# Identity products on TensorE ahead of the turned input, and the meta rows turned later

## The edit

TensorE's stream gets 16 products of the identity by itself, written to a PSUM bank that nothing reads, between its wait for the first constant and its wait for the norm parameters. The meta rows go from the third place of the order to the last, and TensorE turns them behind the first half of the first projection. VectorE's order of scaling and taking is rearranged to fit.

```diff
-        ORDER1 = (0, 1, NT, 2, 3)
+        ORDER1 = (0, 1, 2, 3, NT)
...
                 if i == NT - 1:
                     pe.wait_ge(sem("prm_ready"), 1)
-                    pe.wait_ge(sem("xT_taken"), 3)
+                if i == NT:
+                    pe.wait_ge(sem("xT_taken"), NT)
...
             pe.wait_ge(sem("const_ready"), 1)
+            for _ in range(16):
+                pe.matmul(PS[:, 5, 0:P], ident, ident, start=True, stop=True)
             pe.wait_ge(sem("norm1_loaded"), 16)
             pe.transpose(PS[:, 7, PB:PB + 8], prow[R_N1:R_N1 + 8, 2, :], ident[0:8, 0:8]).then_inc(sem("prm_turned"), 1)
-            for pos in range(NT + 1):
+            for pos in range(NT):
                 turn_x(pos)
...
             for hf in range(2):
-                pe.wait_ge(sem("xT_taken"), 4 + hf)
+                pe.wait_ge(sem("xT_taken"), 3 + 2 * hf)
                 pe.wait_ge(sem("xT_taken_act"), 3 + hf)
                 for k in range(KT):
                     t = pe.matmul(PS[:, b + hf, 0:HALF], ring[0][:, k, 0:P], hnT[:, k, HALF * hf:HALF * hf + HALF],
                                   start=(k == 0), stop=(k == KT - 1))
+                if hf == 0:
+                    turn_x(NT)
...
             scales(1)
-            mean_square(3)
             scales(2)
             take_x(0)
+            mean_square(3)
+            take_x(1)
             scales(3)
             mean_square(4)
-            take_x(1)
+            take_x(2)
             scales(4)
-            take_x(2)
             take_x(3)
             take_x(4)
```

## What the kernel has to compute

```python
def rmsnorm(x, g):
    xf = x.astype(jnp.float32)
    y = xf * lax.rsqrt(jnp.mean(xf * xf, axis=-1, keepdims=True) + EPS)
    return (y * g.astype(jnp.float32)).astype(x.dtype)
...
h = jnp.concatenate([jnp.broadcast_to(meta[None].astype(x.dtype), (B, N_META, D_MODEL)), x], axis=1)
hn = rmsnorm(h, norm1_g[i])
proj = hn @ w_in[i]          # (528 x 1024) @ (1024 x 7184)
q, k, v, og, dlow, glu, gates = jnp.split(proj, IN_OFFSETS, axis=-1)
...                          # gated linear attention, causal convolution, gates, w_out
h = h + hier_moe(rmsnorm(h, norm2_g[i]), ...)   # 64 experts, top 2 of one group
```

## Baseline

| what | value |
|---|---|
| time, median of 3 | 1657.66 us (1653.58 to 1658.02) |
| the profiled execution | 1654.16 us |
| its span | 1652.4 us |
| TensorE busy | 1422.1 us, 86% |
| VectorE busy | 509.0 us, 31% |
| ScalarE busy | 171.6 us, 10% |
| GpSimd busy | 310.6 us, 19% |
| chain that ended last | DMA 47%, PE 46% |

### Its profile

One profiled execution on the slowest core, in us unless ns is written; L12 is line 12 of the kernel. 1 busy time (PEld: TensorE's weight loads), 2 busy tenths in 40 slices (PEclk: granted clock), 3 DMA queues, 4 the chain that ended last, 5 costly groups with the idle time before them and its releaser, 6 DMA issues.

```text
span 1652.4 us, 18352 instructions
## 1 busy us (share of the span) xinstructions
PE 1422.1 (86%) x7904; PEld 819.8 (50%) x7904; DVE 509.0 (31%) x869; ACT 171.6 (10%) x314; POOL 310.6 (19%) x260
## 2 busy tenths in 40 slices
PE   8999999999999996799978777877777787788786
PEld 7887544455555444455444444444444444444442
DVE  2789993445542214411111111111111111101113
ACT  3003213211110000000000000000000000000001
POOL 2587203433330000111100000000000001000000
PEclk9999999899999998799999999999999999999999
DMA  6214221111113634699999999999999999999974
GB/s 214 85 69 154 70 83 51 51 51 52 51 51 105 237 163 178 258 424 424 425 425 424 425 424 424 425 425 426 425 426 424 424 425 425 426 425 425 424 319 180
DMA packets 68992, 468.55 MB, mean 284 GB/s; under 512 B 14995, under 2 KB 23495, under 8 KB 44335
## 3 DMA queue, kind: packets, MB, share of 16 engines
q1 hardware_dynamic: 58751, 456.89, 67.1%
q0 software_dynamic: 10144, 10.47, 1.8%
q10 hardware_dynamic: 16, 0.00, 0.0%
HBM read 467.37 MB, written 24.64 MB: 298 GB/s over the span
## 4 chain that ended last, share of the span: by engine, by line
DMA 47%; PE 46%; POOL 3%; DVE 2%; issue 1%; ACT 0%; POOLq 0%; SPq 0%; DVEq 0%; ACTq 0%
DMA arena<-w_ed 20%; DMA arena<-w_eg 14%; PE PS L608 14%; DMA arena<-w_eu 12%; PE PS L797 7%; PE PS L542 6%; PE PS L812 3%; PE PS L625 3%; PE PS L737 3%; POOL arena L1121 2%; PE PS L668 2%; PE PS L518 1%; PE PS L701 1%; DMA arena<-hn_rows,idx_pair 1%; PE PS L695 0%
## 5 line engine op out<-in xcount | busy, mean ns | idle before, releaser
L797 PE MATMUL PS<-arena 128*64 128x256 f32 x4096 | 496.9, 393 | 101.2 <-DMA arena<-w_eg 80.8
L797 PEld LDWEIGHTS PS<-arena 128*64 128x64 f32 x4096 | 302.5, 136 | 297.9 <-issue 133.7
L812 PE MATMUL PS<-arena 128*64 128x512 f32 x1024 | 234.8, 599 | 66.9 <-DMA arena<-w_ed 66.9
L608 PE MATMUL PS<-arena 128*128 128x512 f32 x576 | 255.1, 599 | 0.7 <-ACT arena L938 0.7
L1672 DVE COPY arena<-PS 128x256 f32<-128x256 f32 x64 | 27.1, 424 | 551.2 <-PE PS L806 551.2
L1195 POOL DMA_INDIRECT y_rows<-arena,to_rows x62 | 61.9, 999 | 689.6 <-ACT arena L1052 681.1
L812 PEld LDWEIGHTS PS<-arena 128*64 128x64 f32 x1024 | 79.9, 137 | 193.8 <-issue 191.1
L608 PEld LDWEIGHTS PS<-arena 128*128 128x128 f32 x576 | 109.3, 193 | 132.4 <-issue 130.4
L1324 DVE SCALAR_TENSOR_TENSOR arena<-arena 128x512 f32<-128x512 f32 x240 | 169.0, 782 | 0.0
L542 PE MATMUL PS<-arena 128*128 128x264 f32 x608 | 136.1, 387 | 1.2 <-ACTq L954 1.2
L542 PEld LDWEIGHTS PS<-arena 128*128 128x128 f32 x608 | 115.3, 190 | 21.7 <-ACTq L954 1.6
(11 more groups left out here) (220 smaller groups left out, 889.1 us busy)
## 6 DMA issues: line engine op xcount, KB each, us to landing
arena<-w_eg SPq DMA_DIRECT2D x64, 2048.0 KB, 47.5
arena<-w_eu SPq DMA_DIRECT2D x64, 2048.0 KB, 46.9
arena<-w_ed SPq DMA_DIRECT2D x64, 2048.0 KB, 47.1
arena<-w_in SPq DMA_DIRECT2D x10, 2048.0 KB, 7.9
arena<-w_in SPq DMA_DIRECT2D x8, 1024.0 KB, 9.7
y_rows<-arena SPq DMA_DIRECT2D x8, 512.0 KB, 12.1
arena<-w_pw SPq DMA_DIRECT2D x2, 2048.0 KB, 8.4
arena<-w_out SPq DMA_DIRECT2D x2, 2048.0 KB, 17.5
```

The lines of the kernel that those rows point to most:

```text
L608: t = pe.matmul(PS[:, b, :], w[:, k, P * c:P * c + P], moving[:, k, 0:T], start=(k == 0), stop=(k == KT - 1))
L797: t = pe.matmul(PS[CAP * g:CAP * g + CAP, bank, 256 * a:256 * a + 256], xv[:, k, col0:col0 + CAP], w[:, k, g], start=(k == 0), stop=(k == ...
L812: t = pe.matmul(PS[CAP * g:CAP * g + CAP, 6 + e, :], hT[e][:, j % 2, j // 2, :], w[:, j, 512 * g:512 * g + 512], start=(j == 0), stop=(j = ...
```

## On the chip

Change in run time: +0.28%.

The changed kernel takes 1661.03 us (median of 11 runs, 1658.65 to 1663.0) against 1656.38 us of the kernel before (11 runs, 1653.58 to 1660.29). The ratio is 1.0028, 95% interval 1.0018 to 1.0037: 4.65 us slower.

A forecast was written before the change was run, and what follows sets the result against it. TensorE was taken to bound the opening stretch. A later start of 6.5 us, less 2.6 saved on the turns, plus half a microsecond for moving meta, was summed to a 4.3 us loss: 1661 us, range 1656.5 to 1667.

The forecast's parts named there:

- No idle time to fill: Before the parameter transpose: products wait for all five constants, start near 5.8 us and end near 12.4, without idle time to fill.
- The chain behind the products: Before the first turn: parameter transpose, copy, mean square, power and scaling follow the products, putting the first turn near 14.1 us.
- The sum to the end of the first projection: Opening to first projection: first half starts at 21.6 us instead of 19.77, end near 31.2 against 26.9.
- When the clock rises: TensorE's first matmuls: low level first, full level 5.8 us after work began, so about 11.6 us with the products.
- The strongest rival: Opening: products raise the clock three microseconds in, turns start by 11.5 us, time stays at 1657; no separate chance given.
- The meta rows cost half a microsecond: First projection: turning meta between its halves adds half a microsecond, including VectorE's copy of 0.3 us and some 0.2 hand-over.
- Nothing behind absorbs it: After the first projection: TensorE goes on without waits and its buffer use releases expert loads, so the shift reaches the end.

## Review

### Why the prediction was right, and where steps of it were wrong

**The outcome and its cause.** 1661 us was forecast within 1656.5 to 1667, with a loss of 4.3 us; 1661.03 was measured, 4.65 us slower, ratio 1.0028 (1.0018 to 1.0037). That the time agrees to 0.03 us is luck: 1661 is 3.3 us above 1657.66, the median of three runs that the forecast started from, and so less than its own sum of 4.3, while the median of eleven runs before is 1656.38. The main cause is that the 16 identity products stand in TensorE's stream between 5.8 us and the transpose of the norm parameters, at a moment when that transpose was ready to run, and push the first turn of x from 7.59 to 14.23 us, 6.64 later, of which faster turns give back only 3.05. The products alone, in the old order, carry 3.67 of the 4.14 us that the table below finds for both parts. With the same 16 products in the idle time from 1.57 us on, and the old order of the tiles, the kernel took 1654.44 us against 1655.49 (ratio 0.9994, 0.9985 to 1.0004). With 48 products instead of 16 in the changed kernel the ratio was 1.0101 (1.0084 to 1.0119).

**No idle time to fill: right.** The forecast said that TensorE's wait for all five constants comes ahead of the products. They started at 5.80 us, released by GpSimd's last constant, while they started at 1.57, released by the identity alone, when they were placed ahead of that wait.

**The chain behind the products: right.** The forecast was that VectorE copies the turned parameters before it takes any mean square, so that copy, mean square, power and diagonal follow the products. The transpose came at 12.52 and the first turn at 14.23 (forecast 14.1). With the products moved behind that transpose, turns followed them at once, at 12.20. The small parameter transposes that follow the first projection, by whose start the kernels are compared here, then came at 29.00 us instead of 31.14.

**The sum to the end of the first projection: right in total.** Forecast: first half at 21.6 us and end at 31.2. Measured: 21.48 and 31.14, against 19.77 and 26.89 before. Its terms were 6.5 us of later start, 2.6 saved on the turns and half a microsecond for the meta rows; the traces have 6.64, 3.05 (the turns take 7.25 us instead of 10.30) and 0.66 (9.66 us from the first half of the projection on, instead of 7.12 and the 1.88 of the meta rows' old place), which make 4.25.

**When the clock rises: a step that was wrong, though the changed kernel's own trace hid it.** The forecast took full pace from 5.8 us after the first work. The rise isn't at a fixed distance. The first 16 matmuls of 128x128, 32 records, took 6.72 us in the traces of before and after, but 5.40 with the order alone and 5.17 with the products alone. At full pace they take 3.8 to 3.9. So low pace cost between 1.4 and 3.0 us, by the run. That the traces of before and after happened to have the same 6.72 is why the sum came out so well; with the same fixed rise, the small transposes were expected 1.4 and 1.6 us too late for the kernels with the order alone and the products alone. The Trainium skill, TensorE: Matmul & The Clock Gate, Part 1, says of this rise that it is "run-variable" and that one shouldn't fit to a specific count of slow matmuls; the traces here agree, with 5.17 to 6.72 us for the same 32 records.

Where turns come first, the end of the first 32 records is VectorE's take of the second tile. These are those rows of the changed kernel (first fence) and of the order alone (second):

```profile
18.11 0.69 DVE L1270 TENSOR_TENSOR arena<-PS,arena 128x512 f32<-128x512 f32 x1 [1.03 <-PE PS L519]
```

```profile
12.94 0.69 DVE L1268 TENSOR_TENSOR arena<-PS,arena 128x512 f32<-128x512 f32 x1 [1.03 <-PE PS L519]
```

The sounder account takes that cost out of each trace, since each kernel pays it once, in products or in turns:

| kernel | small transposes start | first 32 records | less their excess | against before |
|---|---|---|---|---|
| before | 26.89 | 6.72 | 24.05 | |
| changed | 31.14 | 6.72 | 28.19 | +4.14 |
| new order alone | 25.97 | 5.40 | 24.45 | +0.40 |
| products alone | 29.12 | 5.17 | 27.72 | +3.67 |
| changed, products behind the transpose | 29.00 | 6.21 | 26.56 | +2.51 |
| old order, products from 1.57 us | 26.12 | 6.39 | 23.50 | -0.55 |
| changed, products from 1.57 us | 27.77 | 5.90 | 25.64 | +1.59 |
| changed, 48 products | 36.86 | 12.46 for 96 | 35.42 | +11.37 |

All in us. The excess is the third column less 3.88 where turns came first (18.11 less 14.23 in the changed kernel) and less 3.77 where products did (16.44 less 12.67 with the products alone); for 48 products it is 12.46 less 11.02, 3.77 and twice 32 records more in 7.25. The two parts add up: 3.67 and 0.40 make 4.07, against 4.14 for both. The products' part, 3.67, is their own length at full pace, 3.77, to a tenth, and 32 more products add 7.23 where 7.25 is their length. Of the 4.14, 1.63 goes when the products stand behind the parameter transpose (2.51 is left), because they then fill the 1.5 us that TensorE waits for the first diagonal. From 1.57 us on the products would end at 5.34 at full pace, and the transpose can't run before 5.79, so 0.45 of the slow pace is paid in idle time as well: the table has 0.55 less than before. The +1.59 of the changed kernel with products from 1.57 us contains 1.68 of a later fall of the clock in the projection's second half; without it -0.09 is left, near -0.55 and 0.40. Warming up doesn't remove the slow matmuls but moves them from the turns to the products, so where they stand ahead of the transpose the products are a plain addition.

**The strongest rival: its first step came, its outcome didn't.** It was that the products raise the clock much sooner, three microseconds in, and the time stays at 1657. With the products alone the pace did double some 3 us after they began at 5.79 (windows of TensorE: window, its length, busy time with records in brackets, granted clock, DMA share, GB/s):

```profile
8.00:9.00 1.00, 1.00 (x8) 1.00 1.01 376
9.00:10.00 1.00, 1.00 (x12) 1.00 1.09 375
```

The first turn still came at 12.67, the small transposes 2.23 us later than before, and in time this kernel took 2.9 us more than the kernel before where the long GpSimd instruction of the last section was absent, and 4.1 more where it was present. The order alone had its rise early as well, so an early rise isn't the products' gain.

**The meta rows cost half a microsecond: right.** 0.40 us by the table; TensorE's wait for VectorE's copy between the two halves of the projection is 0.38. The 0.66 above is more because four tiles turned without the meta rows between them are through a little sooner.

**Nothing behind absorbs it: right in size; that TensorE goes on without waits was wrong.** Between 35 and 560 us TensorE has waits of up to 3.3 us, and one for ScalarE is 2.9 us where the kernel before has 1.2 (2.9 also with the order alone), so the shift isn't kept exactly. The 4.25 us at the small transposes are 4.42 where the output projection starts (579.45 against 575.03), and 9.97 with 48 products became 9.00 (584.03). In the two profiled executions the difference then grows to 6.2 us of span. Most of that growth comes with the clock, and the matmuls of the router show it, in the windows of TensorE (window, its length, busy time with records in brackets, granted clock, DMA share, GB/s), of the kernel before in the first fence and after in the second.

```profile
640.00:645.00 5.00, 2.98 (x24) 1.00 0.97 408
645.00:650.00 5.00, 0.00 (x0) 0.51 1.05 440
```

```profile
640.00:645.00 5.00, 3.60 (x27) 0.85 0.84 295
645.00:650.00 5.00, 3.58 (x17) 0.50 0.97 411
```

The granted clock fell to its lower level while the changed kernel still had router matmuls to do, and in the kernel before only after them. From the start of the output projection to the first matmul behind the router it is 76.94 us before and 79.69 after. But the kernel with the new order and no products has 79.51, and the one with 48 products 76.95; of all eight traces three have 76.94 or 76.95 and five 79.51 to 79.69, with products and without. So nothing ties it to the change. How often either kernel falls to it in the runs without a trace is not known; the medians differ by 4.65, half a microsecond more than the table's 4.14, while the 6.2 us of the two profiled spans hold one such stretch at either speed.

What stays open: 48 products cost 15.3 us on average, 3.4 more than the 4.65 measured with 16 and the 7.25 of 32 more at full pace.

### What to carry to other kernels

Before adding work to warm an engine, ask what released its first instruction and what is waiting for the next one: the same 16 products were free at 1.57 us and cost 3.7 us at 5.8. In these runs work that warmed the clock ahead of real work was free only in time that the engine would have idled: ahead of the parameter transpose its whole length at full pace was lost, and behind it, where TensorE waits 1.5 us anyway, 2.1 us of it (2.51 less the 0.40 of the new order). And a preparation that others wait for (here a transpose of 0.27 us with 1.7 us of chain behind it) goes ahead of the filler, not behind it.

### What the runs showed of the hardware that was not expected

The clock's rise differs from run to run by about 1.5 us of cost (1.4 to 3.0 us), and the profile's granted clock reads 1.00 there although the pace is half. The same clock fell to 0.50 for some 3 us at 23 us in one run (the changed kernel with its products from 1.57 us on), when TensorE had worked since 9.18 us with one wait of 0.38; why is not known. The Trainium skill, TensorE: Matmul & The Clock Gate, Part 1, warns that the clock's events in a trace have been observed to be unreliable; here the first rise is missing from the column, while the later fall is in it and agrees with the pace (5.51 us for 3.83).

A larger thing is not the change's, for the kernel before shows it too. One GpSimd addition of 128x528 elements, beside VectorE's convolution taps, takes either 1.60 us or 34.72. Both times it starts 4.12 us after the end of the one before it, on the same release. Timelines of GpSimd, the kernel before (first fence) and the products alone (second):

```profile
155.50 1.60 POOL L1127 TENSOR_TENSOR arena<-arena 128x528 f32<-128x528 f32 x1 [4.12 <-ACT arena L957]
```

```profile
157.73 34.72 POOL L1129 TENSOR_TENSOR arena<-arena 128x528 f32<-128x528 f32 x1 [4.12 <-ACT arena L959]
```

TensorE then waits for it through ScalarE (the waits of TensorE from 60 to 250 us, products alone):

```profile
PE PS L544 <- ACTq L956: 25.6, 2, 24.4
```

In the kernel before that wait is 1.2 us. It goes with the two groups of times on one chip, near 1655 and near 1683 us: the three traces with the long addition have spans of 1680.9 to 1685.7 us, the five with the short one 1652.4 to 1664.4. 8 of the 11 runs of the kernel before on that chip were in the upper group, and none of 17 on another chip. Earlier additions of the same kind take 30.6 and 36.1 us in every trace. The Trainium skill, GPSIMD Engine Reference, 1. Specifications, says that GpSimd shares its SBUF interfaces with VectorE and contends with instructions that have two SBUF inputs. VectorE's taps, which read two arrays, run back to back at that time, so the trace agrees, and it shows more: each long addition ends 1.2 us after an unbroken run of taps has ended (the additions at 94.60 and 142.79 us in the kernel before and at 192.45 with the products alone, the taps at 93.44, 141.62 and 191.29), while the short one ends amid the taps. No run here took the taps away, and what decides between 1.60 and 34.72 us is not known. At 28 us this is worth more than the whole change.
